# A hybrid decoder step: distance of value rows behind key rows, order of activation and gate sums, and width of the prompt's scaling

### What is the reference?

```python
(sh1, sc1, g1, sh2, sc2, g2) = silu(c) @ w_ada + b_ada
h  = x * (1 + sc1) + sh1                       # the scaling of the prompt
z  = h @ w_in                                  # RWKV-7, attention and gate columns
...                                            # two branches, sample attention over 4096 cached rows
x1 = LN(alpha * x + g1 * (m @ w_o))
y  = LN(alpha * x1 + g2 * PEER(x1 * (1 + sc2) + sh2))

def peer_ffn(h, wq, keys1, keys2, u_tab, v_tab):
    ...                                        # top 16 of 16384 experts, for each of 8 heads
    gate = jax.nn.softmax(top_s, axis=-1)
    u_e = u_tab[idx]                           # key rows, 1024 floats each
    v_e = v_tab[idx]                           # value rows
    act = jax.nn.gelu(jnp.einsum('td,thkd->thk', h, u_e))
    return jnp.einsum('thk,thkd->td', gate * act, v_e)
```

### What does the change do?

The distance LAG goes from 24 to 20 slots. VectorE's small work takes the second half of the activation ahead of the gate sums. In the opening phase the PSUM tiles of the transposed prompt hold one block of 128 columns for all 512 tokens, in place of four blocks for 128 tokens, so that each scaling is 512 wide; the sample's transposes and the first four blocks stand ahead of the last modulation group, and VectorE scales the sample first.

```diff
-LAG = 24
+LAG = 20
...
-    ring("ada2", "adat1", "ada3", "adat2", "adat3", *[f"x{t}_{u}" for t in range(NT) for u in range(2)], "xs")
+    ring("ada2", "adat1", "xs", "x2", "x3", "ada3", "adat2", "adat3")
+    for k, bank in ((0, 6), (1, 7), (4, 4), (5, 5), (6, 0), (7, 1)):
+        fixed(bank, f"x{k}")
...
+            def turn_x(k):
+                o = begin(f"x{k}")
+                for t in range(NT):
+                    at = t * D + k * P
+                    ins = turn(o[:, P * t:P * (t + 1)], buf("x_rows")[:, at:at + P])
+                end(ins, f"x{k}")
...
+                if j == 2:
+                    pe.wait_ge(x_in, 32)
+                    o = begin("xs")
+                    for k in range(KD):
+                        ins = turn(o[:, NS * k:NS * (k + 1)], buf("xs_rows")[0:8, P * k:P * (k + 1)])
+                    end(ins, "xs")
+                    for k in range(4):
+                        turn_x(k)
             turn_ada(3)
...
+            for k in range(4, KD):
+                turn_x(k)
...
             act.wait_ge(ada_ready, 1)
-            for t in range(NT):
-                for k in range(4):
-                    take(f"x{t}_0", h_t[:, k, P * t:P * (t + 1)], bank(f"x{t}_0")[:, P * k:P * (k + 1)],
-                         ACT.Identity, last=k == 3, scale=ada_t[:, 8 + k, 8:9], bias=ada_t[:, k, 8:9])
+            for k in range(0, KD, 2):
+                take(f"x{k}", h_t[:, k, 0:T], bank(f"x{k}")[:, :], ACT.Identity, scale=ada_t[:, 8 + k, 8:9], bias=ada_t[:, k, 8:9])
...
+            for k in range(1, KD, 2):
+                full(dve, f"x{k}")
+                link(ts(h_t[:, k, 0:T], bank(f"x{k}")[:, :], ada_t[:, 8 + k, 8:9], ada_t[:, k, 8:9], MUL, ADD), job=f"x{k}")
...
-                    side = [gelu_first(n - 1), gate_sums(n), gelu_last(n - 1)]
+                    side = [gelu_first(n - 1), gelu_last(n - 1), gate_sums(n)]
...
-                    side.insert(1, sample_columns())
+                    side.insert(2, sample_columns())
```

More of the change, by code:

```diff
@@ L1088, in _ @@
                     shift_turn()
-            turn_ada(3)
-            pe.wait_ge(x_in, 32)
-            for t in range(NT):
-                for u in range(2):
-                    o = begin(f"x{t}_{u}")
-                    for k in range(4):
[L1095 to L1101, removed]
+                if j == 2:
[6 more added lines that the diff above has]
+                        turn_x(k)
+            turn_ada(3)
+            for k in range(4, KD):
+                turn_x(k)
             end_phase(pe, LOAD)
@@ L2122, in _ @@
             link(nc.vector.tensor_scalar_add(ada_t[:, 8:16, :], ada_t[:, 8:16, :], 1.0), signal=ada_ready, at=1)
[L2123 to L2127, removed]
             full(dve, "xs")
```

### Where does the old version spend its time?

One profiled execution on the slowest core, in us unless ns is written; L12 is line 12 of the kernel. 1 busy time (PEld: TensorE's weight loads), 2 busy tenths in 40 slices (PEclk: granted clock), 3 DMA queues, 4 the chain that ended last, 5 costly groups with the idle time before them and its releaser, 6 DMA issues.

```text
span 2445.8 us, 30571 instructions
## 1 busy us (share of the span) xinstructions
PE 1981.1 (81%) x10334; PEld 835.3 (34%) x10334; DVE 1657.2 (68%) x3941; ACT 301.4 (12%) x655; POOL 1284.5 (53%) x1562
## 2 busy tenths in 40 slices
PE   5999999898889988888887687886776766777576
PEld 4444444443556676432332133331111111111111
DVE  3896798774654369576677767556778787757642
ACT  2112222232111112110000101010000000000000
POOL 0342232224433335666666666666666666666664
PEclk8999999989999989999998999999999999999998
DMA  8785777688686749999999999999998999999997
GB/s 300 273 274 182 221 252 222 199 316 294 218 274 205 245 164 375 404 400 403 404 399 363 365 405 382 382 383 399 374 365 328 379 348 366 373 363 375 374 377 268
DMA packets 264650, 794.62 MB, mean 325 GB/s; under 512 B 33328, under 2 KB 64788, under 8 KB 263992
## 3 DMA queue, kind: packets, MB, share of 16 engines
q0 software_dynamic: 191008, 680.63, 75.4%
q1 hardware_dynamic: 73504, 112.20, 13.3%
HBM read 781.60 MB, written 11.11 MB: 324 GB/s over the span
## 4 chain that ended last, share of the span: by engine, by line
PE 31%; POOL 22%; DVE 19%; issue 12%; DMA 7%; another core or an unknown queue 7%; ACT 1%; PEldq 0%; SPq 0%; PEld 0%; POOLq 0%; DVEq 0%; ACTq 0%
POOL arena L995 22%; PE banks L1020 11%; DVE arena L2913 7%; PE banks L1309 3%; PE banks L1171 2%; PE banks L1176 2%; DMA arena<-in_cache_v 2%; DMA arena<-in_peer_u,arena 2%; PE banks L1438 2%; DMA arena<-in_w_ada 2%; PE banks L1641 1%; DMA arena<-in_peer_v,arena 1%; PE banks L1026 1%; PE banks L1162 1%
## 5 line engine op out<-in xcount | busy, mean ns | idle before, releaser
L1641 PE MATMUL banks<-arena 128*32 128x512 f32 x2048 | 902.0, 635 | 326.3 <-DMA arena<-in_peer_v,arena 215.2
L2913 DVE CUSTOM_DVE_ANT_0 arena<-arena,banks 128x1024 f32<-128x1024 f32 x496 | 600.6, 1214 | 246.7 <-DMA arena<-in_peer_u,arena 170.9
L995 POOL DMA_INDIRECT arena<-in_peer_v,arena x520 | 499.7, 961 | 299.0 <-issue 152.7
L995 POOL DMA_INDIRECT arena<-in_peer_u,arena x520 | 501.1, 964 | 252.3 <-issue 145.9
L1641 PEld LDWEIGHTS banks<-arena 128*32 128x32 f32 x2048 | 179.0, 113 | 963.2 <-issue 519.6
L1020 PE MATMUL banks<-arena 128*128 128x128 f32 (+6 forms) x1512 | 376.6, 404 | 8.5 <-DVE arena L2206 2.7
L971 POOL DMA_DIRECT2D arena<-in_cache_k x256 | 137.4, 537 | 329.9 <-DVE arena L2147 226.9
L1709 ACT ACTIVATE arena<-banks 128x512 f32<-128x512 f32 (+12 forms) x360 | 154.9, 430 | 1247.7 <-remote 428.3
L1020 PEld LDWEIGHTS banks<-arena 128*128 128x128 f32 (+2 forms) x1512 | 234.3, 189 | 152.1 <-issue 135.5
L971 POOL DMA_DIRECT2D arena<-in_cache_v x256 | 137.3, 536 | 232.0 <-PE banks L1309 174.4
L2142 DVE TENSOR_TENSOR arena<-arena 128x512 f32<-128x512 f32 x256 | 175.6, 686 | 19.4 <-DMA arena<-scratch_queries 16.4
(11 more groups left out here) (302 smaller groups left out, 1633.3 us busy)
## 6 DMA issues: line engine op xcount, KB each, us to landing
arena<-in_cache_k POOLq DMA_DIRECT2D x256, 256.0 KB, 3.3
arena<-in_cache_v POOLq DMA_DIRECT2D x256, 256.0 KB, 4.3
arena<-in_w_ada SPq DMA_DIRECT2D x12, 2048.0 KB, 13.0
arena<-in_w_in SPq DMA_DIRECT2D x10, 2048.0 KB, 11.3
arena<-in_peer_wq SPq DMA_DIRECT2D x16, 1024.0 KB
arena<-in_peer_u,arena POOLq DMA_INDIRECT x520
arena<-in_peer_v,arena POOLq DMA_INDIRECT x520
scratch_gates<-arena SPq DMA_DIRECT2D x16, 256.0 KB, 3.6
```

The costliest lines, as they stand in the source:

```text
L995: nc.gpsimd.indirect_dma_start(gathered[:, j, :], None, tables[kind[0]][:, :], OFF(ap=index, axis=0)).then_inc(row_in[j], 16)
L1641: ins = mm(acc[u][32 * j:32 * (j + 1), :], spread[:, n % 2, b, :], gathered_row(("v", t, x))[:, 512 * u:512 * (u + 1)], start=x < 4, stop= ...
L2913: release(nc.vector.tensor_tensor_reduce(out=row, in0=row, in1=h2[:, t, :] if x < WIDE_AT else h2_wide, scale=1.0, scalar=0.0, op0=MUL, op ...
```

### How long did it take before?

| what | value |
|---|---|
| median of 3 runs | 2440.27 us (2435.45 to 2441.76) |
| profiled execution | 2447.42 us, span 2445.8 us |
| TensorE busy | 1981.1 us (81%) |
| TensorE busy from 60 to 180 us | 120.00 us |
| VectorE busy | 1657.2 us (68%) |
| GpSimd busy | 1284.5 us (53%) |
| ScalarE busy | 301.4 us (12%) |
| moved by DMA | 794.62 MB, mean 325 GB/s |

### Faster or slower?

About level: a run takes 0.38% more time than it did.

| | before | changed |
|---|---|---|
| median | 2440.28 us (34 runs, 2428.87 to 2449.68) | 2448.89 us (34 runs, 2441.07 to 2462.76) |
| ratio | | 1.0038, 95% interval 1.0026 to 1.0050 |
| profiled execution | 2447.42 us, span 2445.8 us | 2437.99 us, span 2436.3 us |

The prediction was 2430 us, faster. The two profiled executions are untypical: the changed kernel's was quicker than every one of its 34 timed runs, and that of before was 7 us over its median. Their spans may not be subtracted; what can be compared is where each engine waits.

The account below looks back on a forecast made before the run. The prediction took the expert phase to be bound by its row transfers (DMA share 0.96 in a long stretch). Its terms, -4 - 7.5 - 1.5 + 3 = -10 us, gave 2430 us, range 2415 to 2444.

Parts of the forecast that it names:

- The opening phase: Opening phase: scaling ends 4 to 5 us sooner, most of it carried to the end; -4 us.
- Four wide pieces: Opening phase: four 128x512 scalings on each of ScalarE and VectorE, at 0.60 us each, cost about 2.4 us.
- the scaling: Opening phase: scaling of the transposed prompt starts at about 46.5 us as before and ends near 50 us.
- The roots: Expert phase, finished tiles: VectorE waits about 2 us, not 6.34 us, for ScalarE's root; 2.5 us at each of three, -7.5 us.
- The start and the end of the expert phase: Expert phase: shorter stretches of key rows alone at the start and value rows alone at the end; -1.5 us.
- The late weights: Expert phase: activations ready at slot 18 for use at slot 18, VectorE waiting at once for the tanh; +3 us over 32 groups.
- its strongest way to slower: Expert phase: ScalarE's late starts hold VectorE and value rows, 0.6 us a group more, no root gain; about 2453 us; slower 0.10.

### Why was the prediction wrong?

**The main cause.** The kernel became slower because at a distance of 20 slots a group's weights are often not ready when the value rows want them, and this costs 12 to 17 us, more than the 7 us that the new opening gives. With the distance alone set back to 24 the ratio to the kernel before was 0.9990, with 22 it was 0.9970, and with 20 it is 1.0038 (1.0026 to 1.0050). The spreading product, the one with which TensorE lays out a group's weights for the value rows, waited 4.1 us in all before and waits 110.3 us now. With the distance and the order changed and the opening put back (1.0062), one group was followed link by link: VectorE stood 11.10 us at the tanh, TensorE 9.83 us ahead of the spreading product with value rows behind it, and then GpSimd 4.74 us, because no place in the ring of twelve was given back, and asked for no rows. That the whole loss arises in this way is not shown.

**The opening phase was forecast to give 4 us.** Right in the total: the first projection starts 5.5 us sooner, and the new opening alone gave 0.29% (0.14 to 0.45%), about 7 us, an interval of 3 to 11 us that holds both the 4 and the 5.5 us. Two of its parts were off and offset each other, which was luck. Four wide pieces were to take 2.4 us, at 0.60 us each, and took 3.22 us on ScalarE and 3.35 us on VectorE. And the scaling was to start at 46.5 us as before, but started at 44.83 us, since the transposes moved forward fill an idle stretch of TensorE and the last modulation group behind them runs at the full clock (1.96 in place of 3.47 us).

**The roots were forecast to give 7.5 us, 2.5 us at each of three tiles.** This step failed. At the one place that it was read from, it came out as forecast: VectorE's wait for the root fell from 6.34 to 1.94 us and the DMA share of those 11 us rose from 0.59 to 0.97. But one instance was taken for three, and its wait for lost time. VectorE's waits for the roots of the three finished tiles were 6.02, 6.34 and 1.70 us before and 12.37, 1.94 and 1.70 us after: 14.1 us became 16.0 us. In ten kernels, one execution of each, the effect shows on the whole at the second and third tile (1.70 to 4.91 us in the five at a distance of 20, 1.70 to 9.68 us in the five at 22 or 24), but not at the first (6.07 to 12.37 us against 5.71 to 11.40 us), where the 12.37 us came about because ScalarE copied scores late. The three waits together are 13.6 us in the mean at 20 and 18.7 us at 22 or 24, some 5 us less where 7.5 us were forecast. Nor does the time follow them: the kernel with the new opening alone waited 23.8 us at its roots and had the ratio 0.9971, and the one at 22 waited 9.68 us at the traced root, with a DMA share of 0.64 over 11 us around it, and had 0.9970; with the opening put back and a distance of 20 it was 9.5 us, and the ratio 1.0062.

**The start and the end of the expert phase were forecast to give 1.5 us.** Mixed. From the issue of the last key rows to the end of the span took 69.1 us before and 64.7 us after (2445.8 - 2376.7, 2436.3 - 2371.6); with the opening put back it was 64.5 us, with a distance of 24 66.3 us: about 2 us for the distance, by one execution of each. Against it, the first value rows jam: from 945 to 1000 us the DMA share is 0.94, where it was 1.01; at distances of 24 and 22 with the same opening it was 1.02 and 1.01.

**The late weights were charged with 3 us over 32 groups.** This is the step that turned the sign: the term was right in kind and far too small. It counted slots (ready in slot 18, used in slot 18) and charged 0.1 us a group, less than one tanh takes (0.22 us). The measured price of a distance of 20 is 12 us against 24 (1.0038 - 0.9990) and 17 us against 22, each uncertain by about 6 us. The prediction named the mechanism in its strongest way to slower (late starts of ScalarE hold VectorE at the tanh, and so the value rows) and gave slower 0.10; it had seen one such late start, of about 5 us, in the trace of before. That way's own terms (-4 - 1.5 + 3 + 19 us, nothing for the roots) give about 2457 us, not the 2453 us written.

**What was shown of the way of the weights.** VectorE waits about as long at the tanh with the new order at a distance of 24 as at 20 (50.0 and 56.0 us, against 12.0 us before), and at 24 the spreading product does not wait at all: what differs is the slack behind the tanh. The way of the weights hands over to ScalarE twice, for the tanh and for the copy of the product. With VectorE no longer waiting for the tanh (the weights computed without it), the ratio at a distance of 20 went to 1.0001 (0.9983 to 1.0019) and the product's waits to 70.5 us. With the product and copy moved from two slots ahead of the first value row to directly ahead, nothing covers the copy, and the kernel lost at both distances: 1.0152 at 20, 1.0073 at 24. With no slot of slack for the tanh, or none for the copy, time was lost. At 22, with two slots for each, nothing was lost; one slot was not tried.

**What stays open.** Why moving the spreading product and its copy two slots later costs more than the waits say (at 20 the move takes TensorE's waits for the weights and for ScalarE's copy from 112 us together down to 43 us, and the time still rises by 1.1%; but those 43 us are of an execution 14 us quicker than the median). With the copy uncovered at both distances, 20 still cost 0.8% more than 24, so a cost of the smaller distance that does not go through these waits is not excluded. Why ScalarE starts late is open too. A distance of 20 with the old order of the small work was not tried; by the count of steps its weights would be ready in slot 20, two slots behind the product, so the part of the new order in the loss at 20 is unknown.

### What carries over to other kernels?

The distance between a producer and a consumer in a pipeline is to be counted from the slot in which the last link is ready, and each handover to another engine is to be priced by how late that engine starts things in the trace, not by how long its operation takes. Such slack had a knee here: two slots more brought nothing (24 against 22), two fewer cost 0.7%. A jam that is seen at one traced place is to be looked for at all places of its kind, and in more than one kernel or execution: here the wait at the same place was between 1.70 and 9.68 us in ten kernels, and two of the fastest had it at 8.76 and 9.68 us.

### What did the runs show of the hardware?

ScalarE is busy for 12% of the span and yet often starts late: a copy whose product had ended at 993.11 us started at 1000.49 us, with 4.03 us of idle time straight ahead of it (the kernel with the opening put back); another, in the kernel with the spreading product moved two slots later, began after 1009.29 us on a product that ended at 1005.95 us. The trace names no engine as releaser for it ("remote", "issue"):

```profile
1004.84 1.11 PE L1680 MATMUL banks<-arena 128*128 128x512 f32 x2
...
1006.98 0.28 ACT L1717 ACTIVATE arena<-banks 128x128 f32<-128x128 f32 x1 [7.15 <-issue]
1009.29 0.91 ACT L1717 ACTIVATE arena<-banks 128x128 f32<-128x128 f32 x2 [2.02 <-remote]
1010.25 2.78 PE L1649 MATMUL banks<-arena 128*32 128x512 f32 x6 [4.30 <-ACT arena L1717]
```

These lines are of that second kernel; the copy is the second, 512 wide, of the two that the line at 1009.29 us sums up, and the value product behind it waits 4.30 us. The DMA engines are full all this time (share 1.01 from 1004 to 1012 us). The Trainium skill, in "Runtime: NRT & Kernel Launch", section "Instruction fetch mechanics", says that each engine's sequencer fetches its next block of instructions over a DMA queue of its own while it runs the present one, and calls the cost mostly hidden; no run here shows such a fetch as the cause. In the trace, the two queues marked instruction moved no packet from 984 to 1001 us around the copy at 1000.49 us, and none from 1830 to 1848 us in the kernel before, around its copy at 1841.87 us, which started 5.3 us after its product had ended. So these two copies did not start on instructions that had just been fetched.

TensorE's clock: of the 64 passes of the spreading product the quickest took 591 ns in both kernels, but the median was 592 ns before and 1061 ns after, the longest 697 and 1222 ns; at least half of them now take nearly twice as long. With the opening put back, the two passes at 1002.94 us took 2.07 us at a granted clock of 0.50, which is 1.2 GHz, right behind 9.83 us of idle time, and the granted clock of 1350 to 1700 us was 0.90 with the opening put back against 0.95 with the opening alone. The Trainium skill, in "TensorE: Matmul & The Clock Gate", section "What's actually happening", has 1.2 GHz for an idle TensorE and 2.4 GHz for a busy one, and these passes agree with it. So a wait is paid again in the speed of what follows it.
